# The seam between the experts and the second block: VectorE's and ScalarE's work in another order

**Profiler page.** How to read it: one execution, slowest core, us unless ns; L and a number is a source line. 1 busy time by engine, 2 the same in 40 slices (tenths; PEclk the granted TensorE clock), 3 DMA queues, 4 the chain that set the end, 5 groups by cost and what they waited for, 6 DMA issues and landing times.

```text
span 1650.5 us, 23139 instructions
## 1 busy us (share of the span) xinstructions
PE 1472.7 (89%) x9458; PEld 1186.0 (72%) x9458; DVE 913.1 (55%) x1247; ACT 671.5 (41%) x870; POOL 240.4 (15%) x311
## 2 busy tenths in 40 slices
PE   3999989797669689999869979999999999999997
PEld 2678876575559667656537857679998776799986
DVE  3557536756556767444114885655454746554545
ACT  5324314452233442344014335654344646543444
POOL 0013362230223203011011441010000000000000
PEclk9999999897689888999999979999999999999999
DMA  9768530010332723999997435244554442445541
GB/s 347 277 243 281 158 63 1 4 27 7 91 100 78 270 103 131 347 378 349 396 395 268 156 104 201 93 155 156 202 197 169 176 169 94 153 161 197 202 170 63
DMA packets 152738, 294.16 MB, mean 178 GB/s; under 512 B 33674, under 2 KB 36881, under 8 KB 152632
## 3 DMA queue, kind: packets, MB, share of 16 engines
q1 hardware_dynamic: 136024, 270.50, 46.2%
q0 software_dynamic: 6672, 18.63, 3.6%
q10 hardware_dynamic: 9936, 3.54, 0.8%
HBM read 283.16 MB, written 9.49 MB: 177 GB/s over the span
## 4 chain that ended last, share of the span: by engine, by line
PE 71%; DVE 9%; ACT 6%; issue 5%; DMA 4%; DVEq 2%; ACTq 1%; POOL 1%; POOLq 0%; SPq 0%
PE psum L220 19%; PE psum L221 18%; PE psum L222 18%; DMA raw<-in_moe_w_dram 3%; PE psum L2688 2%; DVE w_low L2507 2%; ACT w_high L2497 1%; PE psum L2622 1%; ACT w_high L185 1%; PE psum L800 1%; DMA raw<-in_w_out_dram 1%; DVE w_low L208 1%; PE psum L817 1%; PE psum L2634 1%; PE psum L3749 1%
## 5 line engine op out<-in xcount | busy, mean ns | idle before, releaser
L190 DVE TENSOR_TENSOR w_low<-raw,w_high 128x4096 fp32r<-128x4096 f32 (+1 forms) x58 | 256.9, 4429 | 235.0 <-ACT w_high L185 233.4
L185 ACT ACTIVATE w_high<-raw 128x4096 fp32r<-128x4096 f32 (+1 forms) x60 | 216.4, 3610 | 131.2 <-DMA raw<-in_w_up_dram 85.8
L220 PE MATMUL psum<-w_high,act_high 128*128 128x512 f32 x320 | 130.1, 407 | 21.7 <-DVE act_low L440 7.9
L222 PE MATMUL psum<-actA_high,w_low 128*128 128x256 f32 x512 | 144.9, 283 | 0.0
L221 PE MATMUL psum<-actA_low,w_high 128*128 128x256 f32 x512 | 144.9, 283 | 0.0
L220 PE MATMUL psum<-actA_high,w_high 128*128 128x256 f32 x512 | 144.8, 283 | 0.0
L2507 DVE TENSOR_TENSOR w_low<-raw,w_high 128x2048 fp32r<-128x2048 f32 x42 | 95.6, 2303 | 69.7 <-ACT w_high L2497 69.6
L221 PE MATMUL psum<-w_low,act_high 128*128 128x512 f32 x320 | 127.8, 399 | 0.0
L222 PE MATMUL psum<-w_high,act_low 128*128 128x512 f32 x320 | 127.7, 399 | 0.0
L220 PE MATMUL psum<-w_high,ff_high 128*128 128x512 f32 x256 | 100.0, 391 | 0.0
L221 PE MATMUL psum<-w_low,ff_high 128*128 128x512 f32 x256 | 99.8, 390 | 0.0
(11 more groups left out here) (583 smaller groups left out, 3213.4 us busy)
## 6 DMA issues: line engine op xcount, KB each, us to landing
raw<-in_moe_w_dram SPq DMA_DIRECT2D x90, 1024.0 KB, 7.9
raw<-in_w_in_dram SPq DMA_DIRECT2D x20, 2048.0 KB, 8.1
raw<-in_w_up_dram SPq DMA_DIRECT2D x16, 2048.0 KB, 8.0
raw<-in_w_down_dram SPq DMA_DIRECT2D x16, 2048.0 KB, 7.7
modw<-in_mod_w_dram SPq DMA_DIRECT2D x12, 2048.0 KB, 11.9
raw<-in_w_out_dram SPq DMA_DIRECT2D x6, 2048.0 KB, 8.7
raw<-in_w_gate_dram SPq DMA_DIRECT2D x4, 2048.0 KB, 7.7
raw<-in_moe_w_dram SPq DMA_DIRECT2D x3, 2048.0 KB, 8.2
```

The lines of the kernel that those rows point to most:

```text
L185: act.activation(WH[n % NSLOT][:, 0:elems], RAW[n % NSLOT][:, 0:elems], ACT.Copy).then_inc(s_wh, 1)
L190: dve.tensor_tensor(WL[n % NSLOT][:, 0:elems], RAW[n % NSLOT][:, 0:elems], WH[n % NSLOT][:, 0:elems].bitcast(F32), ALU.subtract).then_inc( ...
L220: pe.matmul(o, aH, wH, start=start, stop=False)
L222: return pe.matmul(o, aL, wH, start=False, stop=stop)
```

**Timings so far.**

| What | us |
|---|---|
| time, median of 3 runs | 1654.61 (1651.13 to 1658.09) |
| time of the profiled execution | 1652.19 |
| its span | 1650.5 |
| TensorE busy in the span | 1472.7 (89%) |
| VectorE busy in the span | 913.1 (55%) |
| VectorE: `reciprocal` of 128x1024 counts, one instruction | 6.55, at 914.02 |
| VectorE: all of counts and masks at step 13 | from 913.05 to 924.6 |
| VectorE: angles at step 14 | from 955.32 to 958.1 |
| VectorE: low part of half a panel of an expert, 128x2048 | 2.34 |
| VectorE: low part of a second-block panel 128x4096 | 4.43 |
| ScalarE: high parts of the last `w2` panel, two halves | 3.71, at 958.59 |
| loads of second-block panels: first issue; landing after issue (median) | 947.98; 7.8 |
| TensorE: first product of the second block | at 988.32 |

**Computes.**

```python
def moe(h, router_w, router_bias, w1, w3, w2):
    ...
    for e in range(N_EXPERTS):
        hid = jax.nn.silu(t @ w1[e]) * (t @ w3[e])
        out = out + gate[:, e:e + 1] * (hid @ w2[e])
...
x = x + m_x[5] * moe(h2_x, router_w, router_bias, moe_w1[l], moe_w3[l], moe_w2[l])

def second_block(x, p, positions, norm1, w_in, ...):
    cos, sin = rotary_tables(positions, x.dtype)       # angles
    h = x
    for i in range(DEPTH_2):
        z = rmsnorm(h, norm1[i]) @ w_in[i]
        ...
        pool_out = pool_mixer(u, pool_w[i], pool_scale[i])   # sums over 2, 4, 8, 16 rows, divided by cnt
        attn_out = dilated_mixer(q, k, v)                    # masks: (dist >= 0) & (dist <= steps)
```

**Patch.** Counts, masks and their `iota` move from steps 12/13 to step 10, angles from step 14 to step 11, their sine on ScalarE from step 14 to step 12. The counts are computed for the first 16 tokens only, and the rest is filled with a constant. The collected rows of the lists enter the residual at step 13 and not 14, and dense outputs of steps 13 and 14 are scaled and added to the residual one by one. At the end VectorE takes the low part of the last `w2` panel ahead of the output of step 14, spreads the low part of panel `NB` in four quarters between the hidden parts, and ScalarE takes the high part of `NB` ahead of the hidden copies.

```diff
--- before.py
+++ after.py
@@ -2344,9 +2344,10 @@
     def counts_vector(dve):
         dve.wait_ge(C["iota"], 1)
         for g, w in enumerate(WINS):
-            dve.tensor_scalar(cnt[:, g, :], cnt[:, g, :], float(w), None, ALU.min)
+            dve.tensor_scalar(cnt[:, g, 0:WINS[-1]], cnt[:, g, 0:WINS[-1]], float(w), None, ALU.min)
+            dve.memset(cnt[:, g, WINS[-1]:T], 1.0 / w)
         dve.drain()
-        dve.reciprocal(cnt[:, :, :], cnt[:, :, :])
+        dve.reciprocal(cnt[:, :, 0:WINS[-1]], cnt[:, :, 0:WINS[-1]])
 
     def masks_vector(dve):
         for g in range(3):
@@ -2574,7 +2575,7 @@
         for i in LISTED:
             if i in LIST_MADE_AT:
                 list_pool(pool, LIST_MADE_AT[i])
-            if i == LAST:
+            if i == E - 6:
                 const2_iota(pool)
             n, b, to = slots_of(i), nth_list(i) % 2, slice(row_of(i), row_of(i) + slots_of(i))
             pool.wait_ge(X["acc"], since("acc", i + 1))
@@ -2878,13 +2879,13 @@
             if i in GATHERED_AT:
                 later_gather_scalar(act, GATHERED_AT[i])
             both_high(act, n_w3(i + 1))
-            if i == E - 2:
+            if i == E - 4:
                 const2_scalar(act)
         both_high(act, n_w2(E - 1))
+        split_high(act, NB)
         for t in range(NT):
             act.wait_ge(X["hT"], since("hT", turned(E - 1) + t + 1))
             act.activation(hidH[:, :, P * t:P * (t + 1)], bank3(2 + t), ACT.Copy).then_inc(M["hH2"], 1)
-        split_high(act, NB)
         split_high(act, NB + 1)
 
 
@@ -2911,6 +2912,19 @@
 
     def gate_of(i, t):
         return gate[:, t, 0:1] if i == 0 else gater[:, t, place(i):place(i) + 1]
+
+    def scaled_vector(dve, i):
+
+        dve.wait_ge(s_wdone, n_w2(i) + 1)
+        for t in range(NT):
+            dve.scalar_tensor_tensor(out=accm[:, t, :],
+                                     in0=psum[:, 4 + 2 * t:6 + 2 * t, :].rearrange("p b n -> p (b n)"),
+                                     scalar=gate_of(i, t), in1=mg5[:, :], op0=ALU.mult, op1=ALU.mult)
+        dve.drain().then_inc(X["acc"], 1)
+
+    def into_residual(dve):
+        dve.tensor_tensor(xres[:, :, :], xres[:, :, :], accm[:, :, :], ALU.add)
+        dve.drain()
 
     def dense_vector(dve, i):
 
@@ -2950,7 +2964,7 @@
         low_half(dve, n_w1(2), 0)
         for i in range(1, E - 1):
             if i > 1 and not listed(i - 1):
-                dense_vector(dve, i - 1)
+                scaled_vector(dve, i - 1)
             product_vector(dve, i)
             low_half(dve, n_w1(i + 1), 1)
             low_half(dve, n_w2(i), 0)
@@ -2958,48 +2972,45 @@
             low_half(dve, n_w2(i), 1)
             if i in GATHERED_AT:
                 later_gather_vector(dve, GATHERED_AT[i])
+            if i == E - 2:
+                into_residual(dve)
             both_low(dve, n_w3(i + 1))
             if i < E - 2:
                 low_half(dve, n_w1(i + 2), 0)
-            if i == E - 2:
+            if i == E - 3:
                 collect_vector(dve)
                 dve.wait_ge(M["v2_in"], 32)
                 for t in range(NT):
                     dve.tensor_tensor(accm[:, t, :], accm[:, t, :], mg5[:, :], ALU.mult)
                 dve.drain()
-                dve.tensor_tensor(xres[:, :, :], xres[:, :, :], accm[:, :, :], ALU.add)
-                dve.drain()
+                into_residual(dve)
             for const in CONST2.get(i, ()):
                 const(dve)
-        dve.wait_ge(s_wdone, n_w2(E - 2) + 1)
-        for t in range(NT):
-            dve.scalar_tensor_tensor(out=accm[:, t, :],
-                                     in0=psum[:, 4 + 2 * t:6 + 2 * t, :].rearrange("p b n -> p (b n)"),
-                                     scalar=gate_of(E - 2, t), in1=mg5[:, :], op0=ALU.mult, op1=ALU.mult)
-        dve.drain().then_inc(X["acc"], 1)
+        both_low(dve, n_w2(E - 1))
+        scaled_vector(dve, E - 2)
+        into_residual(dve)
         dve.wait_ge(M["silu"], E)
         dve.wait_ge(X["u"], since("u", 1))
         last_product(dve, 0)
-        both_low(dve, n_w2(E - 1))
         dve.wait_ge(M["hH2"], larger_before(E))
         last_hidden(dve, 0)
         dve.wait_ge(s_wdone, n_w3(E - 1) + 1)
         last_product(dve, 1)
-        cosines_vector(dve)
+        low_part(dve, NB, 0, 4)
+        low_part(dve, NB, 1, 4)
         dve.wait_ge(M["hH2"], larger_before(E) + 1)
         last_hidden(dve, 1)
-        dve.drain()
-        dve.tensor_tensor(xres[:, :, :], xres[:, :, :], accm[:, :, :], ALU.add)
-        dve.drain()
-        split_low(dve, NB)
+        low_part(dve, NB, 2, 4)
+        low_part(dve, NB, 3, 4)
         dve.wait_ge(B["gcol"], 1)
         last_vector(dve, 0, 0)
         last_vector(dve, 0, 1)
-        low_part(dve, NB + 1, 0, 4)
         turn_vector(dve, 0, 0, 0, 0)
         turn_vector(dve, 0, 0, 0, 1)
         last_vector(dve, 1, 0)
         last_vector(dve, 1, 1)
+        cosines_vector(dve)
+        low_part(dve, NB + 1, 0, 4)
         for i in range(1, 4):
             low_part(dve, NB + 1, i, 4)
 
@@ -3023,7 +3034,7 @@
         dve.drain()
         dve.tensor_tensor(xres[:, t, cs], xres[:, t, cs], accm[:, t, cs], ALU.add).then_inc(B["xr"], 1)
 
-    CONST2 = {E - 3: (counts_vector, masks_vector), E - 2: (angles_vector,)}
+    CONST2 = {E - 6: (counts_vector, masks_vector), E - 5: (angles_vector,)}
```

**Predicted.** VectorE was taken to bound TensorE at the seam: 10.4 us of waits and 7.6 us lost to half clock made 18 us, about 13 expected back. Forecast 1641.5 us, between 1635 and 1648.

**Outcome.** Faster: a run takes 0.62% less time than it did.

The changed kernel took 1645.17 us (median of 9 runs, 1640.73 to 1648.65), the kernel before 1654.61 us. The ratio is 0.9938, with a 95% interval of 0.9924 to 0.9952: 10.3 us less, between 7.9 and 12.6. Measured again beside the experiments it was 0.9928 (0.9903 to 0.9954).

The account below looks back on a forecast made before the run.

Parts of the forecast that it names:

- Where the path lies: At the seam TensorE is bound by VectorE, whose work ahead of the hidden product makes TensorE stand 10.4 us together.
- Times along the chain: Last w2 split ready near 949, hidden product near 955, before TensorE needs it at 957.3; panel NB landing near 956.
- Collecting takes the place of counts and masks, so step 13 gets no longer: At step 13, 10.6 us of collecting from step 14 replaces counts and masks of 11.5 us, so no lengthening.
- What half clock cost: Behind the first and third stands, 8.3 and 6.9 us of work at 1.2 GHz, half of it lost: 7.6 us.
- The price of the new order: At the seam, ScalarE's early split of NB costs TensorE 1 us; it stands some 3 us before the turned residual.
- nothing behind it should give the shift back: Behind the second block's first product, expected near 975 and not 988, none of the gain should be lost.
- What the prediction took as neutral: Counts, masks and angles go to list steps, where VectorE has idle stretches of 6 to 15 us.

**Why the prediction was right, and where it was mis-sized.**

Here the seam is the stretch from step 13's hidden product to the second block's first product, and a stand is idle time of TensorE. The main cause of the 10.3 us: ahead of the last hidden product VectorE had 10.6 us of collecting and 2.8 us of angles to do, and ScalarE waited for those angles before it copied the last `w2` panel; TensorE stood 10.4 us in the three waits that followed from this backlog, and ran at half clock behind them. In the changed kernel the seam is 13.1 us shorter for the same passes: 7.0 us less idle time of TensorE, and 6.1 us less busy time, as the granted clock there went from 0.92 to 1.00. With constants and lists' rows moved early and the order at the end left as it was, the kernel took 9.9 us less (ratio 0.994), nearly all of the changed kernel's 10.3; with the order at the end of the experts changed alone it did not get faster (1.0012) and TensorE stood 13.8 us in one piece.

**Where the path lies.** The prediction said that VectorE sets the end of the experts, not TensorE and not the loads. Right: the waits of 4.2, 2.6 and 3.6 us became 0, 1.6 and 1.7 us with TensorE's own work unchanged (369 records in the seam before and after), and the seam took 83.4 us instead of 96.5. The prediction put the first product at 975 us, a seam of 83.2 us.

**Times along the chain.** Forecast were 949 for the end of the last `w2` split, 955 for the hidden product and 956 for the landing of the second block's first panel (`NB`). Measured, less the 4.9 us by which this execution reached step 13 later: 949.6, 954.6 and 955.9.

**Collecting takes the place of counts and masks, so step 13 gets no longer.** Right: the hidden product of step 14 started 34.8 us behind that of step 13, and 35.5 us before.

**What half clock cost.** The prediction counted half of some 15 us of work behind the stands as lost, 7.6 us. The windows that it names show the clock, 0.69 and 0.50, but not these lengths. Measured, TensorE's busy time in the seam fell by 6.1 us once the clock stayed at 1.00. So there were some 16.5 us to win, and not 18.

**The price of the new order.** Forecast were 1 us for ScalarE's split ahead of the hidden copy and some 3 us before the turned residual, perhaps with half clock. Measured were 1.6 and 1.7 us, and the clock stayed at 1.00. The forecast of about 13 us at the seam was met (13.1) because these errors cancel: half clock had cost 1.5 us less than was counted, and about as much less of the gain was lost. That part is luck. The split ahead of the copy costs 1.6 us but saves more: with ScalarE's order alone put back, TensorE stood 4.4 us for the second hidden low part and ran 7.5 us at 0.59, and the seam was 6.1 us longer. The Trainium skill's page "TensorE: Matmul & The Clock Gate", in the section "Why this matters for your kernels", advises leaving no idle gaps over about 3 us between bursts. The traces here agree only in part: at the seam, stands of 3.3 to 4.4 us were followed by stretches at 0.50 to 0.76, and those of 1.6 and 1.7 us in the changed kernel by none; but with the constants alone moved one of 3.2 us was followed by none, and near 1300 us stands of 2.8 and of 1.9 us were each followed by half clock in some executions and not in others.

**The step that was mis-sized: "nothing behind it should give the shift back".** It was: VectorE reaches the low parts of the second block's next panel (`NB + 1`) later, and TensorE stands 1.0 us for them, where it did not stand before. From step 13's hidden product to the end the two profiles of the changed kernel are 11.1 and 12.5 us shorter; the 1.4 us between them go with a second stretch of half clock, near 1319 us, that came in one execution and not in the other. So the 13.1 us at the seam were 12.5 us at the end at best, and by the two timings 10.3 (7.9 to 12.6) and 11.9 us. Whether the constants cost anything in the earlier steps that they moved to can't be told: executions reach step 13 up to 7.6 us apart. The predicted 1641.5 us is 3.7 us under the measured median, inside its range of 1635 to 1648.

**What the prediction took as neutral.** It saw only what stood in front of the hidden product and gave counts and masks no worth of their own. With only angles and sine moved (and the `iota` on GpSimd) the kernel gained 4.1 us (1.2 to 7.3), with counts and masks moved too 6.5 us (3.0 to 10.1), and the seam shortened by 4.1 and 7.2 us. The step of 3.1 us starts with VectorE: beside a GpSimd that still builds from the late counts, its chain to the last hidden product takes 18.0 us and not 17.0. TensorE is idle 0.6 us longer for that, and 2.5 us are its same passes at a lower clock. How much of it belongs to the shorter reciprocal, which lets GpSimd start sooner, was not tried.

The seam, with the parts of the change added one by one (us):

| Kernel | seam | TensorE idle | TensorE busy |
|---|---|---|---|
| before | 96.5 | 10.4 | 86.2 |
| angles and sine early | 92.5 | 8.2 | 84.3 |
| counts and masks early too | 89.4 | 7.6 | 81.8 |
| lists' rows early and dense outputs one by one too | 86.3 | 3.8 | 82.5 |
| all, with the new order at the end | 83.4 | 3.3 | 80.1 |

The passes are the same in every row (368 or 369 records), so the last column changes with the clock alone. The shares hold in this order only, since the new order at the end made the seam 1.4 us longer by itself. Its 2.9 us here are nearly all clock, and no time on record shows them: without it the kernel gained 9.9 us, with it 10.3 and 11.9.

**What to carry to other kernels.**

Look at what stands ahead of the one product that TensorE waits for, and move everything that depends on nothing recent into an earlier stage where the engine is idle; an engine that waits for a by-product (ScalarE for the angles) carries the delay on. Judge a reorder of two engines together and after the backlog is gone: the new order at the end alone was worth nothing, and with everything else early its VectorE half without its ScalarE half made the seam longer, 89.5 us against 86.3 without either. Count a wait with the lower clock behind it: here the clock was 6.1 of the 13.1 us. Measure a local change from a mark right ahead of it, since executions differ by several us before they get there.

**What the runs showed of the hardware.**

GpSimd work slows VectorE's instructions that read two operands from SBUF. A 128x1024 `scalar_tensor_tensor` with both tensors in SBUF took 1.28 us with GpSimd idle and 1.40 us beside it, a `tensor_tensor` 1.22 and 1.37 us, while the form that reads one of them from PSUM stayed at 1.28 us. Larger ones lost little: a 128x2048 split took 2.29 and 2.39 us. GpSimd pays more. In the changed kernel the same 128x256 select took 0.40 us beside VectorE's instruction that reads PSUM (928.85 to 931.33), and 2.5 us beside its splits of 2.3 us (from 932.65):

```profile
930.65 0.40 POOL L2334 TENSOR_SCALAR_AFFINE_SELECT band<-band 128x256 f32<-128x256 f32 x1
...
932.66 2.53 POOL L2334 TENSOR_SCALAR_AFFINE_SELECT band<-band 128x256 f32<-128x256 f32 x1
```

The Trainium skill, page "SBUF — State Buffer", section "SBUF: two separate sides", says that VectorE instructions with two SBUF inputs and GpSimd instructions that read SBUF lock a shared pair of ports for their whole length, and that the loser waits. The numbers here agree: GpSimd's instruction got longer by about one split, VectorE's by 0.04 to 0.15 us, less than one select of 0.40 us.

The same wait does not always cost the same clock. A stand of 3.3 us for the residual was followed by 7 us at 0.57 with constants and rows moved early, and by 5.5 us at 0.76 with the constants alone moved. Behind the seam, at 1298 to 1343 us, every profile has a stand of 2.8 us and, 14 to 16 us later, one of 1.9 us. A short stretch at 0.51 followed only the second in the kernel before, both in one execution of the changed kernel and only the first in another. So 1 to 2 us that go with the clock can be chance of one execution (1.4 us between the two profiles of the changed kernel).
